# A decoder layer's MLP: weight-stationary jobs replaced by activation-stationary groups with one Strassen quarter

**Profiler page.** How to read it: one execution, slowest core, us unless ns; L and a number is a source line. 1 busy time by engine, 2 the same in 40 slices (tenths; PEclk the granted TensorE clock), 3 DMA queues, 4 the chain that set the end, 5 groups by cost and what they waited for, 6 DMA issues and landing times.

```text
span 1197.7 us, 19269 instructions
## 1 busy us (share of the span) xinstructions
PE 1181.8 (99%) x6776; PEld 1035.5 (86%) x6776; DVE 853.0 (71%) x1149; ACT 628.7 (52%) x927; POOL 177.6 (15%) x177
## 2 busy tenths in 40 slices
PE   9999999999999999999999999999999999999996
PEld 7888899999989989888888888888888888888885
DVE  5758766786667967676887666877767787666554
ACT  6445455554645657565544555544656454555442
POOL 2907400030322504300000000000000000000341
PEclk9999999999999999999999999999999999999999
DMA  9664543443644543455456454647454746555541
GB/s 361 251 256 170 205 176 140 149 167 140 231 161 171 186 166 141 145 207 202 175 178 252 176 178 172 211 150 271 175 177 140 274 156 221 189 177 187 199 140 70
DMA packets 51455, 224.43 MB, mean 187 GB/s; under 512 B 3792, under 2 KB 4176, under 8 KB 31696
## 3 DMA queue, kind: packets, MB, share of 16 engines
q1 hardware_dynamic: 50688, 220.22, 51.3%
q10 hardware_dynamic: 720, 3.59, 0.8%
HBM read 221.69 MB, written 2.10 MB: 187 GB/s over the span
## 4 chain that ended last, share of the span: by engine, by line
PE 94%; DVE 3%; ACT 1%; issue 1%; POOL 1%; DMA 1%; SPq 0%; DVEq 0%; ACTq 0%; POOLq 0%
PE bank L1303 16%; PE bank L1300 16%; PE bank L1301 15%; PE extra L1557 6%; PE extra L1559 5%; PE extra L1558 5%; PE bank L1305 4%; PE bank L1307 4%; PE bank L1306 4%; PE bank L1346 3%; PE bank L1348 3%; PE bank L1347 3%; DVE w_low L813 1%; PE bank L1570 1%; PE bank L1572 1%; PE bank L1571 1%
## 5 line engine op out<-in xcount | busy, mean ns | idle before, releaser
L813 DVE TENSOR_TENSOR w_low<-staged,w_high 128x1024 fp32r<-128x1024 f32 x311 | 390.1, 1269 | 145.3 <-ACT w_high L433 133.8
L433 ACT ACTIVATE w_high<-staged 128x1024 fp32r<-128x1024 f32 x304 | 314.5, 1053 | 188.9 <-PE bank L1303 80.4
L1301 PEld LDWEIGHTS bank<-part_a,w_low 128*128 128x128 f32 x1408 | 264.6, 188 | 61.3
L1300 PE MATMUL bank<-part_a,w_high 128*128 128x512 f32 x704 | 281.0, 399 | 1.2 <-DVE w_low L813 1.2
L1303 PE MATMUL bank<-part_a,w_high 128*128 128x512 f32 x704 | 278.5, 396 | 0.0
L1301 PE MATMUL bank<-part_a,w_low 128*128 128x256 f32 x1408 | 276.8, 278 | 0.0
L719 ACT ACTIVATE w_high<-staged 128x1024 fp32r<-128x1024 f32 x114 | 119.1, 1059 | 107.8 <-PE extra L1559 85.6
L1133 DVE TENSOR_TENSOR w_low<-staged,w_high 128x1024 fp32r<-128x1024 f32 x114 | 137.4, 1221 | 32.4 <-ACT w_high L719 31.0
L361 POOL TENSOR_TENSOR squares<-x 128x256 f32<-128x256 f32 (+1 forms) x31 | 36.2, 1168 | 681.8 <-DVE x L1257 658.2
L1300 PEld LDWEIGHTS bank<-part_a,w_high 128*128 128x128 f32 x704 | 133.7, 190 | 2.0 <-DVE w_low L813 1.2
L1303 PEld LDWEIGHTS bank<-part_a,w_high 128*128 128x128 f32 x704 | 131.9, 187 | 0.0
(11 more groups left out here) (201 smaller groups left out, 1803.2 us busy)
## 6 DMA issues: line engine op xcount, KB each, us to landing
staged<-in_wup SPq DMA_DIRECT2D x64, 1024.0 KB, 4.8
staged<-in_wdown SPq DMA_DIRECT2D x64, 1024.0 KB, 5.1
staged<-in_wqk SPq DMA_DIRECT2D x32, 1024.0 KB, 4.8
staged<-in_wv SPq DMA_DIRECT2D x12, 1024.0 KB, 4.9
staged<-in_wbc SPq DMA_DIRECT2D x8, 1024.0 KB, 4.8
staged<-in_wmk SPq DMA_DIRECT2D x4, 1024.0 KB, 4.7
staged<-in_woa SPq DMA_DIRECT2D x4, 1024.0 KB, 4.7
staged<-in_wcq SPq DMA_DIRECT2D x4, 1024.0 KB, 4.9
```

The lines of the kernel that those rows point to most:

```text
L433: nc.scalar.activation(w_high[:, job % 2, cols], staged[:, job % 4, cols], ACT.Copy).then_inc(high_ready, 1)
L813: tt(w_low[:, job % 2, cols], staged[:, job % 4, cols], f32(w_high[:, job % 2, cols]), ALU.subtract).then_inc(low_ready, 1)
L1300: mm(out[:, :], high, both, start=first, stop=False)
L1301: last = mm(out[:, 0:T], low, part[:, slot(kt), 0, :], start=False, stop=False)
```

**Starting point.**

- median of 3 runs (range): 1199.12 us (1199.03 to 1199.39)
- profiled execution, its own time / its span: 1199.49 us / 1197.7 us
- PE busy, share of the span: 1181.8 us, 99%
- DVE busy: 853.0 us, 71%
- ACT busy: 628.7 us, 52%
- chain that ended last: PE 94%, DVE 3%, ACT 1%
- granted TensorE clock: 0.998
- HBM traffic over the span: 187 GB/s

**Computes.**

```python
def reference(x, mem, ...):
    ...                                  # x += mixers, x += cross attention
    u = jnp.einsum('bsd,df->bsf', rms_norm(x, g_mlp[l]), w_up[l])         # 2048 -> 8192
    x = x + jnp.einsum('bsf,fd->bsd', jnp.square(jax.nn.relu(u)), w_down[l])  # 8192 -> 2048
    return rms_norm(x, g_final)
```

**Patch.** All up products now run as activation-stationary groups as well, with the same seven products for a quarter of the sum; so do the down products, except for the last eight output tiles of the last quarter, which stay weight-stationary jobs. In all, 72 jobs become 9 more groups (6 to 15) and 8 jobs remain. An up group leaves its result token by feature, so ReLU (scaled by the norm factor) and square act on whole token rows on ScalarE, and TensorE then turns each 128 by 128 block with a transpose (32 a quarter, 128 in all), spread one by one behind matmuls of groups 1 and 2 of each quarter; ScalarE and VectorE split the turned blocks from PSUM. The norm factor of the first quarter is summed later, inside the first group. The turning back of `y` moves from the up jobs of the last quarter to its eight last jobs. Removed lines of the middle functions are mostly left out here.

```diff
--- before
+++ after
 WARM_UP = 8
-SUMMED_QUARTERS = 3
+QUARTERS = 4
+LAST_JOBS = KT // 2
 GROUP_HALVES = 20
-GROUP_STEPS = 12
-QUARTER_HALVES = 2 * QUARTER + 2 * GROUP_HALVES
+UP_STEPS, DOWN_STEPS = 8, 12
+QUARTER_STEPS = 2 * UP_STEPS + 2 * DOWN_STEPS
+QUARTER_HALVES = 4 * GROUP_HALVES
 FREE_STEPS = 8
 H_SUMS, H_B, H_C = 7, 12, 16
...
-            def up(q, i, s, tokens=False):
-                n = q * 16 + i * 4 + s
-                act.wait_ge(half_done, mlp(q, i)(2) + (2 * (JOB_MLP + s) + 2))
-                act.wait_ge(hid_low, n + 1)
-                nc.scalar.activation(spare[:, 1, :], bank[s][:, T:2 * T], ACT.Copy).then_inc(up_moved, 1)
-                act.wait_ge(act_ready, n + 1)
-                if tokens and s % 2 == 0:
-                    act.wait_ge(token_made, q * 8 + 2 * s)
-                nc.scalar.activation(hidden[:, s % 2, :], spare[:, 0, :], ACT.Square).then_inc(sq_ready, 1)
-                act.wait_ge(sq_ready, n + 1)
-                nc.scalar.activation(part_b[:, i * 4 + s, 0, :], hidden[:, s % 2, :],
-                                     ACT.Copy).then_inc(hid_high, 1)
...
+            def relu(q, group, t):
+                act.wait_ge(y_step, group_steps(q, group) - 1 + t)
+                nc.scalar.activation(by_token[:, t, :], common[:, 2 * t:2 * t + 2, :].rearrange("p a c -> p (a c)"),
+                                     ACT.Relu, scale=factor[:, F_X2, T + t:T + t + 1]).then_inc(relu_made, 1)
+            def relu_square(q, group, t):
+                act.wait_ge(relu_made, turned_before(q, group) + t + 1)
+                nc.scalar.activation(by_token[:, t, :], by_token[:, t, :], ACT.Square).then_inc(square_made, 1)
+            def hidden_high(q, group, n):
+                tile = 8 * (group - 1) + 4 * n
+                act.wait_ge(group_turned, turned_before(q, group) + n + 1)
+                if tile == 0:
+                    nc.scalar.activation(quad[:, :, :], hidden_turned, ACT.Copy).then_inc(turned_moved, 1)
+                nc.scalar.activation(part_b[:, tile:tile + 4, 0, :], hidden_turned, ACT.Copy).then_inc(turned_high, 1)
...
+            def rest_of_group(q, group):
+                g, turns = group % 2, group in (1, 2)
+                for n in range(4):
+                    s_sum(q, group, n)
+                if group == 1:
+                    sums_high(part_s, q * 4 + 8, s_high)
+                for n in range(3):
+                    r_tile(q, group, H_B + n, SLOT_RB[g], 2 * group + 1, n)
+                r_tile(q, group, H_B + 3, SLOT_RB[g], 2 * group + 1, 3)
+                r_tile(q, group, H_C, SLOT_RC[g], 2 * group + 1, 0)
+                if turns:
+                    hidden_high(q, group, 1)
+                for n in range(1, 4):
+                    r_tile(q, group, H_C + n, SLOT_RC[g], 2 * group + 1, n)
+            def mlp_group(q, group, ahead=None):
+                turns = group in (1, 2)
+                if turns:
+                    relu(q, group, 0)
+                r_first(q, group, 1)
+                if turns:
+                    relu(q, group, 1)
+                r_first(q, group, 2)
+                if turns:
+                    for t in range(QT):
+                        relu_square(q, group, t)
+                move_common(q, group)
+                r_first(q, group, 3)
+                if turns:
+                    hidden_high(q, group, 0)
+                rest_of_group(q, group)
+                for n in range(4):
+                    (next_group if ahead is None else ahead)(q, group + 1, n)
...
+            def up_step(q, group, n):
+                c11, c12, c21, c22 = (common[:, k, :] for k in range(4))
+                to, one, two = ((c12, c11, bank[2]), (c21, c12, bank[0]), (c22, c21, bank[1]), (c12, c12, bank[1]),
+                                (c11, c11, extra[0][:, :]), (c21, c21, extra[2][:, :]),
+                                (c12, c12, extra[1][:, :]), (c22, c22, extra[3][:, :]))[n]
+                wait_for_step(q, group, n, {0: H_SUMS + 3, 4: H_C + 2, 6: H_C + 4})
+                tt(to, one, two, ALU.add).then_inc(y_step, 1)
...
+            def hidden_lows(q, group, n):
+                tile = 8 * (group - 1) + 4 * n
+                dve.wait_ge(turned_high, turned_before(q, group) + n + 1)
+                if tile == 0:
+                    dve.wait_ge(turned_moved, q + 1)
+                tt(part_b[:, tile:tile + 4, 1, :], hidden_turned, f32(part_b[:, tile:tile + 4, 0, :]),
+                   ALU.subtract).then_inc(turned_low, 1)
...
+            def rest_of_group(q, group, ahead, late_sums=False):
+                g, turns, up = group % 2, group in (1, 2), is_up(group)
+                step, last = (up_step, UP_STEPS) if up else (down_step, DOWN_STEPS)
+                middle = ((0,), (1, 2), (3,), ()) if up else ((0, 1), (2, 3), (4, 5), (6, 7))
+                s_sum(q, group, 0)
+                s_sum(q, group, 1)
+                if group == 1:
+                    sums_of_tokens(quad[:, :, :], q * 4 + 4)
+                for n in (2, 3):
+                    if late_sums:
+                        sum_of_weights(q, group, n)
+                    s_sum(q, group, n)
+                r_tile(q, group, H_B, SLOT_RB[g], 0)
+                r_tile(q, group, H_B + 1, SLOT_RB[g], 1)
+                for n in middle[0]:
+                    step(q, group, n)
+                r_tile(q, group, H_B + 2, SLOT_RB[g], 2)
+                for n in middle[1]:
+                    step(q, group, n)
+                r_tile(q, group, H_B + 3, SLOT_RB[g], 3)
+                for n in middle[2]:
+                    step(q, group, n)
+                if group == 1:
+                    sums_low(part_s, s_high, q + 1, s_low)
+                r_tile(q, group, H_C, SLOT_RC[g], 0)
+                if turns:
+                    hidden_lows(q, group, 1)
+                for n in middle[3]:
+                    step(q, group, n)
+                for n in range(1, 4):
+                    r_tile(q, group, H_C + n, SLOT_RC[g], n)
+                ahead(q, group + 1, 0)
+                ahead(q, group + 1, 1)
+                step(q, group, last - 4)
+                step(q, group, last - 3)
+                ahead(q, group + 1, 2)
+                step(q, group, last - 2)
+                step(q, group, last - 1)
+                ahead(q, group + 1, 3)
+            def mlp_group(q, group, ahead=next_group):
+                for n in range(1, 4):
+                    sum_of_weights(q, group, n)
+                    r_first(q, group, n)
+                if group in (1, 2):
+                    hidden_lows(q, group, 0)
+                if group == 2:
+                    dve.wait_ge(y_clear, 1)
+                rest_of_group(q, group, ahead)
...
+            def last_job(i, s, ends=False):
+                upper, lower = x[:, i * 4 + s, :], x[:, i * 4 + (LAST_JOBS + s), :]
+                if not (ends and s >= 2):
+                    last_split(i, s + 2, 0)
+                dve.wait_ge(y_turned, i * 4 + (s + 1))
+                tt(upper, upper, extra[s][:, 0:T], ALU.add).then_inc(y_added, 1)
+                tt(lower, lower, extra[s][:, T:2 * T], ALU.add).then_inc(y_added, 1)
+                dve.wait_ge(half_done, last_half(i) + (2 * s + 2))
+                dve.wait_ge(y_added, i * 8 + (2 * s + 2))
+                tt(lower, lower, bank[s][:, 0:T], ALU.add).then_inc(x_wide, 1)
...
-            def r_half(q, g, first, n, unit):
-                at = down_half(q, g)
-                slot, cols = half_slot(first + n)
-                pe.wait_ge(low_ready, at + (first + n + 1))
-                pe.wait_ge(hid_low, q * 16 + (1 + 4 * unit + n % 2 * 2 + 2))
+            def turn_blocks(q, group, n):
+                for j in range(4):
+                    for t in range(QT):
+                        yield nc.tensor.transpose(hidden_turned[:, j, t * P:(t + 1) * P],
+                                                  by_token[:, t, (4 * n + j) * P:(4 * n + j + 1) * P], ident)
+            def r_half(q, group, h, n, unit, opened, turns=()):
+                part = part_a if is_up(group) else part_b
+                slot, cols = half_slot(h)
+                pe.wait_ge(low_ready, group_half(q, group) + (h + 1))
+                turns, turned = iter(turns), None
                 for k in range(2):
                     kt = 4 * unit + n % 2 * 2 + k
                     high, low = (w[:, slot, cols][:, k * 512:(k + 1) * 512] for w in (w_high, w_low))
                     for t in range(QT):
                         out = extra[2 * t + n // 2]
                         tokens = slice(t * P, (t + 1) * P)
-                        opens = unit == 1 and n % 2 == 0 and k == 0 and t == 1
+                        opens = unit == 1 and n % 2 == 0 and k == 0 and 2 * t + n // 2 not in opened
                         ends = unit == 3 and n % 2 == 1 and k == 1
-                        mm(out[:, :], part_b[:, kt, 0, tokens], high, start=opens, stop=False)
```

(259 more changed lines are left out.)

428 lines of the change are left out of this document (163 added, 265 removed).

**After the run.** The edit cost 0.81% of the run time.

The changed kernel takes 1209.17 us (median of 4 runs, 1207.32 to 1209.74) against 1199.07 us (median of 4): 1.0081 times as long, 95% interval 1.0064 to 1.0099. It is slower by 10.1 us by the medians.

What follows compares the result with a forecast made beforehand. TensorE, busy for 99% of the span, was taken to bound the kernel where the change acts. Slots -22, transposes +14, group 1 waits +10 and first group +1 gave +3 us: 1202 us, range 1191 to 1210.

Steps and rivals of the forecast that it cites:

- The saving: TensorE, MLP products: nine more groups in place of 72 jobs save about 22 us.
- The transposes: TensorE, hidden blocks: 128 new transposes, spread behind matmuls, cost about 0.11 us each, 14 us in all.
- The waits in each quarter's group 1: TensorE waits on ScalarE's and VectorE's fixed lists ahead of the seven products: 2.5 us a quarter, 10 us in all.
- The first group: Very first group, whose weight sums are made late: a loss of 1 us.
- The sum, +3 us: Whole kernel: -22 + 14 + 10 + 1 = +3 us, giving 1202 us.
- stalls in each quarter's group 2: Groups 2: if they stall too, the kernel takes 1210 us.
- The way to the other side: ScalarE's and VectorE's lists keep ahead as in the earlier down groups, waits almost vanish: about 1192 us.

**Why it came out slower, and what of the prediction held.**

The main cause: the groups do save what their fewer slots (a slot is one matmul of 512 columns or two of 256) promise, 21.1 us, but 128 transposes cost TensorE 15.0 us, and waits for VectorE cost some 13 us more: 8.9 us by the order of the lists in each quarter's group 1 (its second up group), 4.5 us by the late weight sums in the very first group. Without the transposes, with the splits reordered and without the first group's weight sums the kernel took 1177.86 us, 21.5 us under the 1199.39 us of the kernel before beside it; the changed kernel took 1209.17 us, 10.1 us over the 1199.07 us beside it.

- The saving, forecast as 22 us from the pace of the slots (192 slots of 0.233 us against 186 of 0.227 us): held. Eight jobs take 44.59 us, a group without transposes and waits 42.25, and nine of them save 21.1 us.
- The transposes, forecast as 14 us at 0.11 us each: held. Each puts 0.117 us between two matmuls, and with all 128 left out the kernel took 1192.92 us, 16.2 us less, with the waits unchanged.
- The waits in each quarter's group 1, forecast as 2.5 us a quarter because the splits of the weight sums stand behind the turned blocks and the token sums: held, 2.2 us a quarter, 8.9 in all. That it was the order and not the amount of work is shown by one edit that only moves the splits of two weight sums ahead of those of the turned blocks: 1199.73 us, 9.4 us less, and no wait left there.
- The first group, forecast to lose 1 us because its weight sums are made late: this is the term that was mis-sized. The mechanism was right, but the loss was 4.5 us in the profile (6.7 us over a group without transposes and waits, less the 2.2 us that the first jobs of the kernel before lost), and taking the sums away saved 6.5 us (1202.65 us). VectorE makes a sum (1.2 us) and only then can ScalarE (1.06 us) and VectorE (1.2 us) split it, one after the other, while a product (six matmuls) takes TensorE 1.36 us: so TensorE waited 1.2, 1.5 and 2.0 us ahead of the first, third and fourth of the four products with weight sums there. The forecast put one small delay where three such chains follow one another: one for the first two sums, then one for each of the other two.
- The sum, +3 us, fell short of the +7.8 us between the two profiled executions by 4.8 us: 3.5 us are the first group; the transposes, the smaller saving and each quarter's group 2 (its first down group, 1.0 us over its 16 transposes in all, with no wait shown) are about 1 us each; groups 1 and the seams around the down groups before give back about 1 us each, and 0.5 us lie outside the MLP. Another 2 us lie between the profiled execution of the changed kernel (1207.32 us) and its median (1209.17 us). In two other runs with the same waits in the first group the granted clock fell to 0.50 behind them, at a price of 1.6 us; without the sums of the first group the executions lay within 0.8 us of each other, with them within 2.4 us. The mean granted clock of the changed kernel's two longest executions, 0.995 against 0.996 in the other two, points to the same fall. But the longer ones were not traced, so where their clock fell is not shown.
- The measured time lies 0.8 us inside the upper end of the forecast's range, 1210 us, and in part that is luck: that end was priced for stalls in each quarter's group 2, which took 1.0 us in all. What carried the time there was the first group and, as far as is known, the clock.

The way to the other side that was named, lists that keep ahead, was priced at 1192 us. With the splits reordered and nothing left out it came only to 1199.73 us, level with the kernel before (1.0001, 0.9991 to 1.0010), mainly since the first group's loss stayed (50.5 us in the traced execution against 42.25 of a group without transposes and waits). Besides, a saving of 22 us less 14 us of transposes was forecast, and 21.1 less 15.0 came.

**What to carry to other kernels.**

Where an engine that sets the pace takes its operands from two others in fixed order, put nothing that waits for that engine's newest result ahead of work that is already free: moving the splits of two weight sums was worth 9.4 us here. Price a layout that needs transposes by how far they push the next matmul apart (0.117 us here, 15.0 in all) against the slots it saves (21.1 us), before any wait is counted. And where a sum is made, split high and split low in turn by two engines, count the whole chain against one product's length.

**What the runs showed of the hardware.**

The granted clock did not always take the same course behind the same waits. In the run with the splits reordered TensorE waited 1.2, 1.6 and 2.0 us in the first group, and as the work came back the clock fell to 0.50 (1.2 GHz) for about 3 us; in the profiled execution of the changed kernel it stayed at 1.00 behind waits of 1.2, 1.5 and 2.0 us. What decided between the two is not shown. The Trainium skill, "TensorE: Matmul & The Clock Gate", What's actually happening, gives 1.2 and 2.4 GHz as the clock's two states. The traces agree, with 0.43 us a matmul at one and 0.23 at the other.

A float32 transpose put behind a matmul of 512 columns cost the same 0.117 us one by one as the transposes of the kernel before did in pairs (0.11 us each), so spreading them made them no cheaper.
